# Column vectors and lambda / log_dt rows of a two-layer hybrid block: loaded contiguously from the ACT queue and transposed by PE

**Profile.** The page is one execution under the profiler, slowest core; times in us unless marked ns, Lnnn a source line. Parts: engine busy times, 40 slices in busy tenths (PEclk is TensorE's granted clock), DMA queues, the critical chain, the costliest instruction groups (busy, mean ns, idle before and its releaser), DMA issues.

```text
span 1808.6 us, 23003 instructions
## 1 busy us (share of the span) xinstructions
PE 1729.3 (96%) x8610; PEld 1468.6 (81%) x8610; DVE 1250.4 (69%) x1177; ACT 912.0 (50%) x788; POOL 268.1 (15%) x411
## 2 busy tenths in 40 slices
PE   7999998999899999889999999999999999999994
PEld 6888778999788887778888888888888888888883
DVE  1183745445404646559888889889898888898895
ACT  2220003533212210247777777777777777776772
POOL 6810521384220026100000000000000000000000
PEclk9999999999899989979999999999999999999997
DMA  9532138655355202549999999899999899998991
GB/s 247 160 113 70 53 117 217 203 187 181 99 147 163 93 30 81 195 172 371 366 333 365 352 348 376 322 371 368 325 369 377 319 373 346 348 376 323 371 375 41
DMA packets 229329, 454.07 MB, mean 251 GB/s; under 512 B 7904, under 2 KB 78560, under 8 KB 229264
## 3 DMA queue, kind: packets, MB, share of 16 engines
q1 hardware_dynamic: 227120, 448.33, 70.2%
q0 software_dynamic: 2144, 4.86, 1.7%
HBM read 452.10 MB, written 1.05 MB: 251 GB/s over the span
## 4 chain that ended last, share of the span: by engine, by line
PE 89%; DVE 5%; issue 2%; POOL 2%; ACT 1%; DMA 1%; DVEq 0%; SPq 0%; ACTq 0%; POOLq 0%
PE bank L947 82%; PE bank L1302 2%; PE bank L1366 1%; DMA raw<-in_w_in_dram 1%; PE bank L1130 1%; PE bank L992 1%; ACT split L772 1%; PE bank L1140 1%; DVE y_l L1760 1%; PE bank L1385 0%; POOL stat L631 0%; DVE h_att L1554 0%; DVE h_t L1448 0%; DVE stat L1438 0%; DVE work L1509 0%
## 5 line engine op out<-in xcount | busy, mean ns | idle before, releaser
L1434 DVE TENSOR_TENSOR split<-raw,split 128x2048 fp32r<-128x2048 f32 x336 | 768.0, 2290 | 112.3 <-ACT split L772 108.7
L772 ACT ACTIVATE split<-raw 128x2048 fp32r<-128x2048 f32 x336 | 643.5, 1918 | 224.5 <-PE bank L947 224.5
L947 PE MATMUL bank<-split,xe_h 128*128 128x512 f32 x1792 | 576.3, 393 | 1.1 <-DVE xe_l L1725 1.1
L947 PEld LDWEIGHTS bank<-split,xe_h 128*128 128x128 f32 x1792 | 337.7, 188 | 72.0 <-issue 1.4
L947 PE MATMUL bank<-split,xe_l 128*128 128x512 f32 x896 | 349.8, 390 | 0.0
L947 PE MATMUL bank<-split,et_h 128*128 128x512 f32 x896 | 286.9, 391 | 2.1 <-DVE et_l L1746 2.1
L947 PE MATMUL bank<-hT,raw 128*128 128x256 f32 x960 | 217.3, 387 | 0.0
L947 PEld LDWEIGHTS bank<-hT,raw 128*128 128x128 f32 x960 | 184.7, 194 | 29.5 <-issue 3.8
L630 POOL TENSOR_SCALAR stat<-stat 128x1 f32<-128x1 f32 (+1 forms) x10 | 1.9, 193 | 1390.4 <-DVE stat L1442 1157.1
L947 PEld LDWEIGHTS bank<-split,et_h 128*128 128x128 f32 x896 | 168.9, 189 | 37.4 <-DVE et_l L1746 2.3
L947 PEld LDWEIGHTS bank<-split,xe_l 128*128 128x128 f32 x896 | 169.1, 189 | 33.5
(11 more groups left out here) (330 smaller groups left out, 1743.1 us busy)
## 6 DMA issues: line engine op xcount, KB each, us to landing
raw<-in_moe_w_gate_dram SPq DMA_DIRECT2D x112, 1024.0 KB, 6.3
raw<-in_moe_w_up_dram SPq DMA_DIRECT2D x112, 1024.0 KB, 6.0
raw<-in_moe_w_down_dram SPq DMA_DIRECT2D x112, 1024.0 KB, 5.5
raw<-in_w_in_dram SPq DMA_DIRECT2D x36, 1024.0 KB, 5.2
raw<-in_ffn_w_gate_dram SPq DMA_DIRECT2D x11, 1024.0 KB, 5.5
raw<-in_ffn_w_up_dram SPq DMA_DIRECT2D x11, 1024.0 KB, 5.3
raw<-in_ffn_w_down_dram SPq DMA_DIRECT2D x11, 1024.0 KB, 5.0
raw<-in_w_o_dram SPq DMA_DIRECT2D x8, 1024.0 KB, 5.2
```

Source lines behind the costliest of these rows:

```text
L772: act.activation(whi[(N_SPLIT + j) % SPLIT], raw[s], ACT.Copy).then_inc(S("hi_full"), 1)
L947: ins = pe.matmul(dst, lhs, rhs, start=start, stop=stop)
L1434: dve.tensor_tensor(wlo[m], raw[s], whi[m].bitcast(F32), ALU.subtract).then_inc(S("lo_full"), 1)
```

**Starting point.**

| what | value |
|---|---|
| median of three runs | 1802.44 us (1801.52 to 1803.65) |
| the profiled execution | 1810.3 us, span of its records 1808.6 us |
| PE matmul busy | 1729.3 us, 96% of the span |
| DVE, ACT, POOL busy | 1250.4, 912.0, 268.1 us |
| granted TensorE clock, mean of the span | 0.967 |
| HBM read | 452.10 MB, 251 GB/s over the span |

**Task.**

```python
for l in range(DEPTH):
    u, hq, hf, hi, hg, cq, ckv, kidx, widx, gates = jnp.split(h @ w_in[l], split_at, axis=-1)
    y_ssm = s5_branch(u, ssm_log_dt[l], ssm_lambda_re[l], ssm_lambda_im[l], ...)
    y_hg  = hgrn2_branch(hq, hf, hi, hg, lower_bounds[l], hgrn_norm_g[l], hgrn_w_out[l])
    y_att = dsa_branch(cq, ckv, kidx, widx, attn_q_norm_g[l], attn_kv_norm_g[l], ...)
    g = jax.nn.sigmoid(gates).reshape(bsz, seq, 3, D_MODEL)
    mixed = g[:, :, 0] * y_ssm + g[:, :, 1] * y_hg + g[:, :, 2] * y_att
    h = layer_norm(DEEPNORM_ALPHA * h + mixed @ w_o[l], ...)
    h = layer_norm(DEEPNORM_ALPHA * h + (swiglu(h) if l % 2 == 0 else moe(h)), ...)
```

**Change tried.** The small inputs of both layers are loaded once, as rows. ACT's program now begins with eight DMAs: one for log_dt of both layers (`dt_rows`, 8 rows), two for the lambdas (`lam_rows`, 8 rows of 128 elements for each layer and part), five for the column vectors (`col_rows`, 18 rows of 128 elements). DVE spreads log_dt over 128 elements into `lam_rows` (two copies of 8x128 elements). PE transposes the six 8x128 pieces of `lam_rows` into bank 4 and `col_rows` into bank 5, behind the transposes of `x` and ahead of the first weight block. ACT copies the two banks to `lam_t` and `cols`, which replace `lam`, `scol` and `lbl`. POOL's four loads of `lam` and six of `scol` and `lbl` go, in both layers; of `col_in` only the load of `hgn` is left.

```diff
     for g in range(4):
         use(g, "xT", g)
+    use(4, "lam"), use(5, "cols")
...
             def tables(l):
 
-                pool.dma_start(lam[:, 0, :], lam_re[l].rearrange("(j g) p -> (g p) j", g=2),
-                               allow_slow_non_contiguous=True).then_inc(S("lam_in"), 16)
...
+                lam = lam_t[:, l]
                 pool.wait_ge(S("dt"), LAYER(l))
...
-                cols = [(0, ssm_d[l]), (2, b_glu[l]), (4, q_norm_g[l])]
-                for c, src in cols:
-                    pool.dma_start(scol[:, c:c + 2], src.rearrange("(m p) -> p m", p=P),
-                               allow_slow_non_contiguous=True).then_inc(S("col_in"), 16)
...
             def ssm_exps(l):
-                act.wait_ge(S("lam_in"), 64 * LAYER(l))
-                act.activation(sc[:, 0, :], lam[:, 2, :], ACT.Exp).then_inc(S("dt"), 1)
+                act.activation(sc[:, 0, :], lam_t[:, l, 2, :], ACT.Exp).then_inc(S("dt"), 1)
...
+            act.dma_start(dt_rows, log_dt.rearrange("l (j g) -> j l g", g=2)).then_inc(S("dt_in"), 16)
+            for c, src in enumerate((lam_re, lam_im)):
+                act.dma_start(lam_rows[:, :, c, :], src.rearrange("l (j g) p -> j l (g p)", g=2)).then_inc(S("lam_in"), 16)
+            for c, src in ((D_COL, ssm_d), (GLU_COL, b_glu), (QN_COL, q_norm_g), (KVN_COL, kv_norm_g), (LB_COL, lb_logits)):
+                src = src.rearrange("l (m p) -> (l m) p", p=P)
+                act.dma_start(col_rows[c:c + src.shape[0], :], src).then_inc(S("cols_in"), 16)
             for g in range(4):
                 tb, kk = divmod(g, 2)
                 evac(hT[:, 4 * kk:4 * kk + 4, tb * P:(tb + 1) * P], ("xT", g), by(P))
+            evac(lam_t.rearrange("p l c j -> p (l c j)"), ("lam",), lambda b: b[:, 0:DEPTH * 3 * STILES])
+            evac(cols[:, 0:18], ("cols",), lambda b: b[:, 0:18])
+            taken(act, "lam")
             ssm_exps(0)
...
+            pe.wait_ge(S("lam_in"), 32), pe.wait_ge(S("dt_rows"), DEPTH)
+            b = bank_for("lam")
+            for i in range(DEPTH * 3):
+                ins = pe.transpose(b[:, STILES * i:STILES * (i + 1)], lam_rows[:, i // 3, i % 3, :], ident[0:STILES, 0:STILES])
+            done(ins, "lam")
+            pe.wait_ge(S("cols_in"), 80)
+            done(pe.transpose(bank_for("cols")[:, 0:18], col_rows, ident[0:18, 0:18]), "cols")
...
+            dve.wait_ge(S("dt_in"), 16)
+            for l in range(DEPTH):
+                dve.tensor_copy(lam_rows[:, l, 2, :].rearrange("j (g p) -> j g p", g=2),
+                                dt_rows[:, l, :].unsqueeze(2).to_broadcast((STILES, 2, SSM_N))).then_inc(S("dt_rows"), 1)
```

More of the change, by code:

```diff
@@ L225, in hybrid_kernel @@
         jf = sb("jf", [P, P], I32)
-        lam = sb("lam", [P, 3, STILES])
+        lam_t = sb("lam_t", [P, DEPTH, 3, STILES])
         mag = sb("mag", [P, STILES])
@@ L231, in hybrid_kernel @@
         ccT = sb("ccT", [P, 2, 2, P])
-        scol = sb("scol", [P, 11])
-        lbl = sb("lbl", [P, 2, 2])
+        cols = sb("cols", [P, 24])
         hgn = sb("hgn", [P, HG_K])
@@ L321, in hybrid_kernel @@
         b_tmp = place("b_tmp", [P, 2, STILES, SSM_C], F32, ssm_base + 5120)
+        lam_rows = place("lam_rows", [STILES, DEPTH, 3, P], F32, ssm_base + 8192)
+        dt_rows = place("dt_rows", [STILES, DEPTH, 2], F32, ssm_base + 12288)
+        col_rows = place("col_rows", [18, P], F32, ssm_base + 12544)
+        D_COL, GLU_COL, QN_COL, KVN_COL, LB_COL = 0, 2 * DEPTH, 4 * DEPTH, 6 * DEPTH, 7 * DEPTH
+        assert LB_COL + 4 == 18
+        lb_diff, lb_low, lb_span = cols[:, 18:20], cols[:, 20:22], cols[:, 22:24]
         assert max(mix_end, ffn_end, moe_end) <= nc.sbuf_usable_end
@@ L798, in _ @@
                     act.wait_ge(S("lb_diff"), 1)
-                    act.activation(scol[:, 7:9], lbl[:, 1, :], ACT.Sigmoid).then_inc(S("lb_sig"), 1)
+                    act.activation(lb_low, lb_diff, ACT.Sigmoid).then_inc(S("lb_sig"), 1)
                 evac(hv, ("hv", l), by(256))
@@ L804, in _ @@
                 evac(ccT[:, 1].rearrange("p b n -> p (b n)"), ("cct", l), lambda b: b[:, 256:512], scale=-1.0)
-                act.wait_ge(S("col_in"), 112 * L)
+                taken(act, "cols")
                 for f in range(2):
                     evac(cT[:, f, :], ("cqT", l), lambda b: b[:, 256 * f:256 * f + 256], last=f == 1,
-                         scale=scol[:, 4 + f:5 + f])
-                evac(cT[:, 2, :], ("kviT", l), lambda b: b[:, 0:256], last=False, scale=scol[:, 6:7])
+                         scale=cols[:, QN_COL + 2 * l + f:QN_COL + 2 * l + f + 1])
+                evac(cT[:, 2, :], ("kviT", l), lambda b: b[:, 0:256], last=False, scale=cols[:, KVN_COL + l:KVN_COL + l + 1])
                 evac(cT[:, 3, :], ("kviT", l), lambda b: b[:, 256:512])
@@ L859, in _ @@
                         act.wait_ge(S("gelu"), L)
-                    ins = act.activation(ysig[:, m, :], src, ACT.Sigmoid, bias=scol[:, 2 + m:3 + m])
+                    c = GLU_COL + 2 * l + m
+                    ins = act.activation(ysig[:, m, :], src, ACT.Sigmoid, bias=cols[:, c:c + 1])
                 ins.then_inc(bank_free[plan[("glu", l)][0]], 1)
@@ L1483, in _ @@
                 taken_by(("hg", l), ins)
-                dve.wait_ge(S("col_in"), 112 * L)
+                dve.wait_ge(S("col_in"), 16 * L)
                 hgs8 = hgs.rearrange("p b (h k) -> p (b h) k", k=HG_K)
@@ L1612, in _ @@
                         for m in range(2):
-                            ins = dve.scalar_tensor_tensor(ys[:, m, :], uT[:, m, :], scol[:, m:m + 1],
+                            c = D_COL + 2 * l + m
+                            ins = dve.scalar_tensor_tensor(ys[:, m, :], uT[:, m, :], cols[:, c:c + 1],
                                                            b[:, 256 * m:256 * m + 256], ALU.mult, ALU.add)
```

20 lines of the change are left out of this document (8 added, 12 removed).

**Effect.** The kernel now needs 0.58% less time.

| what | before | after |
|---|---|---|
| median of 20 runs each, on the same chips | 1804.1 us (1801.2 to 1813.59) | 1797.07 us (1789.39 to 1803.08) |
| ratio after / before | | 0.9942, interval 0.9928 to 0.9955 |
| the profiled execution | 1810.3 us, span 1808.6 | 1799.71 us, span 1798.0 |
| granted TensorE clock, mean of the span | 0.967 | 0.971 |

Against the 1802.44 us on which the prediction stands, the ratio gives 1792.0 us: a gain of 10.4 us (8.1 to 13.0), where 9.7 was predicted. The two profiled executions are 10.6 us apart; both are from the slowest cluster of their kernel.

The account below looks back on a forecast made before the run. PE bounds the kernel (89% of the chain), so gains lie only where it idles or runs at its lower clock. Terms -6.6 + 0.6 - 3.7 = -9.7 us give a median of 1792.7 us, range 1789.5 to 1803.5.

Parts of the forecast that it names:

- its first term: At the start: taking the element-wise loads out lets PE run cq and kvi without the wait, -6.6 us.
- its third: Layer 0's scores and levels: POOL's tables end before DVE's scores start, -3.7 us.
- Element-wise loads, -6.6: At the start: without the single-element loads kvi lands ahead of PE; cq and kvi take 12.3 us, not 18.9.
- The split: Of the 6.6 us at the start, 3.5 is the wait for kvi and the rest the lower clock.
- Transposes, +0.6: Ahead of cq: seven transposes and their waits let PE go on at 11.2 us, not 10.60; bounds 0 and 1.3.
- ACT's issues, nothing: ACT's start: eight issues of 0.43 us, 3.4 us in all, cost nothing unless one takes over 0.6 us.
- POOL earlier by 12.5: Layer 0's tables: 8.4 us from the earlier exponential, some 4.1 from six dropped issues; tables end at 82.6 us.
- Scores and levels, -3.7: Layer 0: tables and scores miss one another by some 1 us, so it looks like layer 1; bounds nothing and 3.7.
- Rival A: Front gain alone, POOL's chain still overlapping DVE's scores: -6.0, or 1796.4 us; 17%, including a gain in between.
- Rival B: At the start: ACT's small loads are held up behind SP's weight issues and PE waits; 1803 to 1805 us; 25%.
- The range: Whole kernel: low end 1789.5 us with both gains and transposes for nothing, high end 1803.5 us, into the late-rows case.

Follow-up runs that it names:

- elementwise_spare: Changed kernel plus layer 0's four element-wise loads of lambda and log_dt on POOL, into a tile that nothing reads; ratio 0.9976 to the kernel before.
- cols_only: Changed kernel with only the column vectors as rows; lambda and log_dt again element by element on POOL; ratio 0.997 to the kernel before.
- pool_late: Changed kernel with ten 128x1024 memsets on POOL ahead of layer 0's tables; ratio 0.9966 to the kernel before.
- elementwise_act: Kernel before with layer 0's four element-wise loads of lambda and log_dt issued by ACT instead of POOL; ratio 0.9997 to the kernel before.
- before_short: Kernel before with layer 0's last table doubling replaced by two clears; ratio 0.9978 to the kernel before.
- loads_late: Changed kernel with ACT's eight DMAs moved behind its copies of hT; ratio 1.0006 to the kernel before.
- lam_only: Changed kernel with only lambda and log_dt as rows; the columns again element by element on POOL; ratio 0.9931 to the kernel before.
- after_again: Changed kernel, unchanged, profiled once more; 1800.31 us.

**Why the prediction was right, and where its steps missed.**

The sum came out near the measured time, with its first term right and its third right in size but not in cause.

*Element-wise loads, -6.6.* Right in mechanism and size: 6.5 us. `elementwise_spare` brings the wait back with the loads alone, `cols_only` shows that the columns have no part in it. The split was too firm: the lower clock's share is 2.8 us in the kernel before, and nothing in variants that wait 3.23 us or less. How the single elements slow the weights is open: on the software queue the engines' time is full, as the prediction read it, and from ACT's queue it is not (0.37).

*Transposes, +0.6.* Mis-sized: 0.12 us. The step charged the seven transposes and DVE's copies in full behind DVE's end at 9.91. PE has a pause of about a microsecond there in which it waits for ACT's last `hT` copy (1.04), whose cover the step overlooked. And DVE's chain ended 0.94 us earlier (its last `par` operation started at 8.82 in place of 9.76, the copies at 8.89): four of its operations (L1409) take 0.61, 0.58, 0.34 and 0.32 us in the kernel before, from 4.32 to 7.25, while POOL issues the loads of `lam`, and 0.23 each in the changed kernel, where POOL issues nothing. With the old loads back, in `elementwise_spare`, they take 0.62, 0.58, 0.34 and 0.33 again.

*ACT's issues, nothing.* Right; 0.32 us each, not 0.43, and the first copy of `hT` moved from 7.04 to 7.21 behind `x`'s transposes.

*POOL earlier by 12.5.* By 13.8 us: 9.6 from the exponential (8.4 predicted, since it starts at 10.50 and not 11.7) and about 4 from the issues that went. Its end was put at 82.6 and came at 81.27; the margin to the scores was 1.8 us and not 1.

*Scores and levels, -3.7.* The size came (73.9 to 70.2), the cause given for it holds for a small part. The step reads "so the overlap of POOL and DVE costs 3.7 us" from layer 0 against layer 1; but the two differ in the clock as well (0.74 and 1.00), and the experiments take the two apart:

| kernels | scores | index products to prob | level 2, gate block behind it |
|---|---|---|---|
| before, three profiles | 4.70 us | 73.9, 73.9, 73.6 us | 3.06, 8.0 to 8.2 us |
| pool_late, elementwise_act | 6.34, 6.29 | 76.9, 76.9 | (one row), 8.72, 8.46 |
| cols_only, before_short, loads_late | 1.12 to 1.13 | 73.3, 73.2, 73.3 | 3.06, 8.8 to 8.9 |
| lam_only, elementwise_spare | 1.12, 1.13 | 71.9, 71.9 | 1.68, 8.86 |
| after, after_again | 1.13, 1.12 | 70.2, 70.2 | 1.68, 7.17 |

The seven profiles of the last three lines all have short scores and layer 1's waits at the levels; what parts them is how much they lose to the lower clock at level 2 and the gate block, from nothing to 3.1 us. With level 2 at the same 3.06 us, the overlap cost 0.3 to 0.7 us (73.6 to 73.9 against 73.2 to 73.3), and the other 3 us are a clock that stayed up in the changed kernel. In the five other variants with short scores it did not, and what decides it is open. That the term came out at 3.7 is therefore in good part luck. A longer overlap does cost: 3.0 us more than before in `elementwise_act`, 6.7 more than the changed kernel in `pool_late`. Of the rule in the Trainium skill, "SBUF — State Buffer", section "Who interferes with whom", that the later of two such operations waits for the other: the trace agrees for DVE, with scores of 6.34 / 3 = 2.1 us each beside POOL operations of 1.9 to 2.4 and 0.37 without. POOL's own operations hardly change (1.90 to 1.95 and 2.35 us, with DVE beside them or not).

*From the profile to the median.* The sum stands against a profiled execution of 1810.3 us, and the prediction carried the difference over to the median of 1802.44 unchanged. The one is from the slower cluster of the runs, the other from the faster, and no profile shows an execution of the faster one; so nothing shows that the terms at the lower clock (2.8 and 3 us) hold there. The gain is 10.4 us by the ratio, 9.5 by the means and 7.0 by the medians of the 20 runs: that 9.7 was met within 0.7 us is in part luck.

*Rival A* did not come about in the changed kernel. Its condition was made in `pool_late`, which gives 0.9966, or 1796.3 us, against 1796.4 forecast; but the figures agree by luck. The rival put the levels at their old 73.9 us, they took 76.9, and the part behind the prob transpose came out 6.3 us shorter.

*Rival B* was wrong in its condition and about right in its price. ACT's issues are not held up by SP's: 0.28 to 0.34 us in the middle of SP's of 2.92 and 3.06, in `loads_late` and in the changed kernel. The rule of the Trainium skill, "Perfetto Trace Analysis", section "DMA Instruction — HWDGE (DVE, Sync)", of a shared descriptor block that is locked for one instruction's whole generation, would have held them up if SP's long issues were generation; for these loads the trace does not show it. Only ACT's own element-wise issues took long (3.64 us for two). So what SP's long issues wait for did not hold up ACT's; what it is, no run tells. When the rows do come late, the time comes out where B put it, though its terms do not: PE starts cq at 17.33 (B: 19), u comes at 32.64 (34 to 36), the early tables give back 0.6 us and not 3.7, and the ratio of 1.0006 makes 1803.5 us (1803 to 1805).

*The range* of 1789.5 to 1803.5 holds 1792.0.

**What to carry to other kernels.**

A load of a few kilobytes in single elements can cost more than a megabyte: look for a stretch in which little is moved though large transfers have been issued, whether the DMA engines show as busy (share 1.03, software queue) or not (0.37, ACT's queue). A row load and a transpose on PE cost next to nothing if the rows are issued before the stream and the transposes lie in a pause that is there anyway; issued nine microseconds later the same loads cost the whole gain. And before a front is made earlier, ask whom it will meet: `elementwise_act` gained 3.3 us at the start and paid 3.0 of them to a POOL chain that had not moved. Last, where two stretches differ in an overlap and in the clock, the difference belongs to neither until a variant takes one of them away.

**What the runs showed of the hardware.**

**The rest of the program comes in steps of 6 us.** From the first prob transpose of layer 0 to the end of the span all these kernels have nearly the same work, but the time is one of three:

| kernel | prob transpose | span | the rest | clock 160 to 200 us | clock 640 to 700 us |
|---|---|---|---|---|---|
| before, three profiles | 163.79, 163.00, 163.90 | 1808.6, 1807.5, 1808.4 | 1644.8, 1644.5, 1644.5 | 0.83, 0.79, 0.83 | 0.86 |
| after, after_again | 153.66, 153.75 | 1798.0, 1798.6 | 1644.3, 1644.9 | 0.79 | 0.88 |
| cols_only | 163.15 | 1801.1 | 1638.0 | 1.00 | 0.86 |
| pool_late | 160.33 | 1798.8 | 1638.5 | 1.00 | 0.87 |
| elementwise_spare | 159.00 | 1797.6 | 1638.6 | 1.00 | 0.88 |
| before_short | 160.31 | 1798.9 | 1638.6 | 1.00 | 0.87 |
| elementwise_act | 163.53 | 1801.6 | 1638.1 | 1.00 | 0.86 |
| loads_late | 166.39 | 1805.0 | 1638.6 | 1.00 | 0.86 |
| lam_only | 156.95 | 1788.8 | 1631.9 | 1.00 | 1.00 |

Two windows of the changed kernel and the same two of `lam_only` (PE busy first, PEclk, DMA share and GB/s last):

```profile
160.00:200.00 40.00, 38.98 (x170) 32.49 (x171) 19.51 (x30) 3.57 (x7) 13.12 (x11) 0.79 0.10 34
640.00:700.00 60.00, 59.28 (x252) 47.30 (x252) 38.82 (x50) 4.07 (x7) 33.24 (x26) 0.88 0.17 57
```

```profile
160.00:200.00 40.00, 36.76 (x208) 30.78 (x208) 26.07 (x34) 4.67 (x8) 17.38 (x13) 1.00 0.11 34
640.00:700.00 60.00, 57.15 (x271) 44.77 (x270) 43.57 (x54) 4.07 (x7) 37.19 (x29) 1.00 0.18 57
```

With each of the two drops to the lower clock go 6 to 7 us, as much as the whole front gain. The clusters in the runs go with the clock too (20 runs of the kernel before: 12 at 1801.2 to 1804.8, 8 at 1809.0 to 1813.6). Of 64 further runs of it on two chips the mean granted clock is on record: 39 take 1800.9 to 1805.7 us with a clock of 0.972 to 0.976, 25 take 1808.6 to 1813.4 with 0.965 to 0.968, and none lies between. The changed kernel's 20 runs have 0.979 at 1789.4 to 1791.2 us, 0.973 to 0.976 at 1792.9 to 1797.5 and 0.971 at 1799.4 to 1803.1. So one and the same kernel drops more often or for longer in some executions than in others. In which stretches, no run shows: the three profiles of before and the two of after are all from the slowest clusters, and that each pair or trio looks alike says nothing of the faster runs. A difference of a few microseconds between two variants is therefore read from the stretch in question, not from the span: the profiles of before and after happen to be alike behind the prob transpose, so there the two agree.

**After a wait for weights the clock fell in some kernels and not in others.** It fell during or behind waits of 3.54, 4.12 and 4.03 us (before, three profiles) and 3.39 us (`cols_only`); it did not behind 3.23 (`elementwise_spare`), 2.18 (`elementwise_act`) and 1.94 (`before_short`). Whether the length of the wait decides is open. Where kvi ran at full clock its 32 matmuls took 5.57 us against 7.25 to 8.43.

**A slow stretch with a clock of 1.00 in its rows.** In `lam_only` the windows at 10 to 12 and 12 to 14 us hold 6 matmuls each (11 in the changed kernel at 12 to 14), and cq with kvi takes 14.39 us in place of 12.45; `before_short` has 7 in its window at 12 to 14 us and 8.75 us for cq in place of 7.14. The records give 1.00 for these windows. Six in 2 us is also the pace of cq in `loads_late` at 18 to 22 us, where the clock column says 0.50. In `lam_only` the pace and the column disagree, and what held PE up was not settled.
